# Gate and up products by turns into two banks, in the up phases of a two-layer encoder step

**Profile.** One profiled execution on the slowest core, in us unless ns is written; L12 is line 12 of the kernel. 1 busy time (PEld: TensorE's weight loads), 2 busy tenths in 40 slices (PEclk: granted clock), 3 DMA queues, 4 the chain that ended last, 5 costly groups with the idle time before them and its releaser, 6 DMA issues.

```text
span 1187.0 us, 23338 instructions
## 1 busy us (share of the span) xinstructions
PE 1171.9 (99%) x8992; PEld 1163.4 (98%) x8992; DVE 793.3 (67%) x1175; ACT 583.4 (49%) x862; POOL 155.5 (13%) x190
## 2 busy tenths in 40 slices
PE   9999999999999999999999999999999999999996
PEld 9999999999999999999999999999998999999996
DVE  7665655677768666565886655556989856655566
ACT  6444444466645444434564443434795544443353
POOL 0000011212232000012220000111307300000122
PEclk9999999999999999999999999999999999999998
DMA  6555444743345454354464454445453654444542
GB/s 240 180 175 166 141 160 150 272 141 107 107 156 189 162 177 161 130 168 167 155 212 149 170 177 140 150 160 189 150 166 124 202 180 151 172 155 143 173 146 97
DMA packets 37645, 193.22 MB, mean 163 GB/s; under 512 B 4017, under 2 KB 6209, under 8 KB 26065
## 3 DMA queue, kind: packets, MB, share of 16 engines
q1 hardware_dynamic: 35968, 186.81, 46.9%
q0 software_dynamic: 1040, 4.51, 1.0%
q10 hardware_dynamic: 576, 1.05, 0.3%
HBM read 188.78 MB, written 3.58 MB: 162 GB/s over the span
## 4 chain that ended last, share of the span: by engine, by line
PE 93%; DVE 4%; ACT 2%; DMA 1%; issue 1%; SPq 0%; DVEq 0%; ACTq 0%
PE bank L1189 30%; PE bank L1190 30%; PE bank L1191 30%; PE bank L1222 1%; DVE w_lo L797 1%; DMA raw<-in_up 1%; DVE conv L931 1%; DVE u_ext L944 0%; ACT w_hi L518 0%; PE bank L1236 0%; PE bank L1206 0%; PE bank L1238 0%; DVE conv L960 0%; PE bank L1250 0%; PE bank L1263 0%
## 5 line engine op out<-in xcount | busy, mean ns | idle before, releaser
L518 ACT ACTIVATE w_hi<-raw 128x1024 fp32r<-128x1024 f32 (+2 forms) x410 | 370.7, 927 | 341.4 <-PE bank L1191 328.2
L797 DVE TENSOR_TENSOR w_lo<-raw,w_hi 128x1024 fp32r<-128x1024 f32 (+2 forms) x410 | 449.4, 1114 | 79.2 <-ACT w_hi L518 77.2
L1189 PE MATMUL bank<-xg_hi,w_hi 128*128 128x288 f32 x1536 | 456.6, 297 | 0.6 <-DVE w_lo L828 0.4
L1190 PE MATMUL bank<-xg_lo,w_hi 128*128 128x288 f32 x1536 | 453.3, 295 | 0.0
L1191 PE MATMUL bank<-xg_hi,w_lo 128*128 128x288 f32 x1536 | 451.1, 294 | 0.0
L1189 PEld LDWEIGHTS bank<-xg_hi,w_hi 128*128 128x128 f32 x1536 | 288.8, 188 | 1.7 <-issue 1.1
L1191 PEld LDWEIGHTS bank<-xg_hi,w_lo 128*128 128x128 f32 x1536 | 289.1, 188 | 0.0
L1190 PEld LDWEIGHTS bank<-xg_lo,w_hi 128*128 128x128 f32 x1536 | 288.3, 188 | 0.4
L1189 PE MATMUL bank<-h_hi,w_hi 128*128 128x288 f32 x704 | 208.0, 295 | 0.0
L1190 PE MATMUL bank<-h_lo,w_hi 128*128 128x288 f32 x704 | 207.7, 295 | 0.0
L1191 PE MATMUL bank<-h_hi,w_lo 128*128 128x288 f32 x704 | 206.6, 294 | 0.0
(11 more groups left out here) (188 smaller groups left out, 1272.4 us busy)
## 6 DMA issues: line engine op xcount, KB each, us to landing
raw<-in_up SPq DMA_DIRECT2D x85, 1024.0 KB, 4.8
raw<-in_down SPq DMA_DIRECT2D x64, 704.0 KB, 4.0
raw<-in_qkv SPq DMA_DIRECT2D x24, 512.0 KB, 4.6
raw<-in_ple SPq DMA_DIRECT2D x16, 640.0 KB, 3.8
raw<-in_lru_in SPq DMA_DIRECT2D x12, 512.0 KB, 4.7
raw<-in_lru_o SPq DMA_DIRECT2D x8, 640.0 KB, 3.8
raw<-in_wo SPq DMA_DIRECT2D x4, 1024.0 KB, 5.2
raw<-in_lru_g SPq DMA_DIRECT2D x8, 512.0 KB, 5.2
```

Of the source, the lines that this page charges most:

```text
L518: nc.scalar.activation(w_hi[slot][:, cols], raw[slot][:, cols], ACT.Copy).then_inc(w_hi_done, 1)
L797: nc.vector.tensor_tensor(w_lo[slot][:, cols], raw[slot][:, cols], w_hi[slot][:, cols].bitcast(F32), ALU.subtract).then_inc(w_lo_done, 1)
L1189: nc.tensor.matmul(out, w_hi[slot][:, cols], hi[:, k, 0:width], start=start, stop=False)
L1190: nc.tensor.matmul(out, w_hi[slot][:, cols], lo[:, k, 0:width], start=False, stop=False)
```

**Old kernel.**

| what | value |
|---|---|
| median of 3 runs | 1189.72 us (1189.6 to 1190.09) |
| the profiled execution: its time, its span | 1188.74 us, 1187.0 us |
| TensorE busy | 1171.9 us, 99% of the span |
| VectorE, ScalarE, GpSimd busy | 793.3, 583.4, 155.5 us |
| DMA, mean over the span | 163 GB/s |
| chain of work that ended last | PE 93%, DVE 4%, ACT 2%, DMA 1%, issue 1% |

**Reference program.**

```python
def swiglu(x, w_gate, w_up, w_down):
    return (jax.nn.silu(x @ w_gate) * (x @ w_up)) @ w_down

def layer_forward(x, p_i, norm_g, w1g, w1u, w1d, w2g, w2u, w2d, w_pe, w_pg, mix):
    x = x + 0.5 * swiglu(rmsnorm(x, norm_g[0]), w1g, w1u, w1d)
    y, st = mix(rmsnorm(x, norm_g[1]))
    x = x + y
    x = x + 0.5 * swiglu(rmsnorm(x, norm_g[2]), w2g, w2u, w2d)
    x = x + (p_i @ w_pe) * jax.nn.sigmoid(rmsnorm(x, norm_g[3]) @ w_pg)
    return x, st
```

**Modification.** In every group of the up phases but group 0, the products take turns between the two outputs: for each chunk k and each of the three parts, first the gate's bank and then the up output's. The wait for the second half of the low weights (`parts + 2`) stands ahead of the group's first product; it stood ahead of tile 8 of 16 (`part_a`). In group 1 of the first phase the mean stays after the first 18 products.

```diff
@@ -1399,6 +1399,20 @@
                         if phase is not PHASES[0]:
                             mean(stage)
                         return
+                    if kind == "up":
+
+                        pe.wait_ge(w_lo_done, parts + 2)
+                        for k in range(KD):
+                            if phase is PHASES[0] and turn is None and n == 1 and k == MEAN_AT // 2:
+                                mean(0)
+                            for w, x_part in ((w_hi, 0), (w_hi, 1), (w_lo, 0)):
+                                for o in range(2):
+                                    cols = slice((o * KD + k) * P, (o * KD + k + 1) * P)
+                                    last = nc.tensor.matmul(pair[o], w[slot][:, cols], xg[x_part][:, k, :],
+                                                            start=k == 0 and w is w_hi and x_part == 0,
+                                                            stop=k == KD - 1 and w is w_lo)
+                        last.then_inc(tiles_done, 1)
+                        return
                     for o, (out, operand, ks, opens, closes) in enumerate(outs):
                         if kind == "qkv" and o == 1 and n > 1:
                             pe.wait_ge(pair_free, phase.first_pair + (n if n > 2 else 1))
```

**Effect.** Slower: a run takes 0.61% more time than it did.

The changed kernel took 1197.50 us (median of 4 runs, 1195.91 to 1198.03), the kernel before 1189.81 us (4 runs, 1189.6 to 1190.09): a ratio of 1.0061, 95% interval 1.0049 to 1.0074, 7.7 us slower by the medians. The profiled execution took 1197.86 us with a span of 1196.1 us, 9.1 us more than the span before.

The account below looks back on a forecast made before the run. The prediction took TensorE to bound the kernel where the change acts. Late low weights at the phase openings added 3.4 + 0.2 + 0.9 = 4.5 us to 1189.7, giving 1194.2 us, range 1192.0 to 1195.8.

Parts of the forecast that it names:

- TensorE bounds the kernel, so a late start is carried to the end: First up phase: TensorE busy in all of a 100 us stretch at full clock; no idle time later to swallow delays.
- Group 1 of the first phase starts 4.2 us later and saves 0.8 us of waiting for the mean: +3.4: First phase opening: group 1 waits for its second half of low weights, done near 18.75 us; net +3.4 us.
- The sum ended there, with every product at 131.7 ns: Whole kernel: product step stays at 131.7 ns, full clock; loss is 3.4 + 0.2 + 0.9 = 4.5 us.
- Group 3's low weights come 0.2 us late: First phase, group 3: the later mean delays its second half of low weights to about 0.2 us after its start: +0.2.
- 0.45 us each at the second and third up phase, where the low weights come later than TensorE: Group 1 openings at 366.2 and 608.6 us; second half of low weights done at 366.63 and 609.01: +0.45 us each.
- Turns between banks count as 0: Up groups: nothing seen by which turns between two banks shorten or lengthen the weight-swap step, so 0 us.
- The forecast's way to a faster kernel: 4,032 products at 120 ns instead of 131.7 give 47 us back, about 1147 us; chance of over 0.2% faster 0.07.

**Why the prediction was right in direction and too low.**

Main cause: moving the wait for the up output's low weights to the head of the group made TensorE idle for 4.1 us ahead of group 1 of the first phase, and its clock fell to half in that idle time. The change in that one group alone took 1195.63 us against the 1190.48 us of the kernel before in the same series, and with the old order kept in group 1 of every up phase the kernel took 1190.84 us. With only the wait moved and every product in its old place it took 1197.41 us.

The forecast was 1194.2 us, range 1192.0 to 1195.8; the time was 1197.50 us. Its steps:

- *TensorE bounds the kernel, so a late start is carried to the end.* Right: the delay of the opening is still in the span, at 9.1 us with the later terms.
- *Group 1 of the first phase starts 4.2 us later and saves 0.8 us of waiting for the mean: +3.4.* Right. Right behind the last product of group 0 it would have started at 14.81 us; it started at 19.08, 4.27 later. Less 0.8 it is 3.5 us.
- *The sum ended there, with every product at 131.7 ns.* This step failed: the forecast priced an idle time of 4 us by its length and left out what it does to the clock. The granted clock was 0.50 from 19 to 25 us, where two products took 0.48 us in place of 0.26. VectorE's first row on the outputs of group 3 (`gate_in`, 35.18 us before, 41.65 after) is 6.47 us later; less 3.5 us of late start, and 0.26 us by which this execution's first product was late anyway (8.36 against 8.10 us), 2.7 us are the clock's. With TensorE kept at work through the wait on a spare bank, the clock stayed at 1.00 and the time was 1194.97 us, 2.5 us less: near the 1194.2 us forecast without this term.
- *Group 3's low weights come 0.2 us late.* They did not: none of the three waits for low weights is there. The forecast let these subtractions move as far as the group's start. They follow `rstd`, VectorE's reciprocal behind the mean, which in the kernel before began only when VectorE was through with three subtractions ahead of it, at 20.98 us, though its input was ready at 19.91; so a later mean moves them by less. With TensorE kept at work through the wait, at full clock, they came 2.25 us later than before (29.75 against 27.50 us) and `gate_in` of group 3 came 4.13 us later (39.31 against 35.18); in the changed kernel it is 4.36 and 6.47 us.
- *0.45 us each at the second and third up phase, where the low weights come later than TensorE.* The place was right, the size low. The waits are 0.42 and 0.44 us, but from the mean's first row to the third product behind it there are now 373.72 - 372.24 = 1.48 us, against 366.46 - 365.64 = 0.82 before; in the third phase 1.45 against 0.76. That is 0.7 us each, more than the wait by itself. With only the wait moved it is 1.48 us as well (373.89 - 372.41), so the excess comes with the wait and not with the turns; that the overlap of the products around the wait is lost too is the likely reason, which no run shows.
- *Turns between banks count as 0.* Nearly right: 6.356 in place of 6.347 us a group, 9 ns for 48 products, 0.7 us over some 80 groups. With only the wait moved the group stayed at 6.347 us, so this part is the turns'. The forecast's way to a faster kernel, a shorter step from one product to the next by turns, did not come: the step is 6.356 / 48 = 132.4 ns.

From these terms the difference of the profiled spans is made: 0.3 + 3.5 + 2.7 + 1.4 + 0.7 = 8.6 of 9.1 us. A second fall of the clock near 909 us, under the last heading, adds 0.7 us; the sum is then 9.3, 0.2 too much.

The page "TensorE: Matmul & The Clock Gate" of the Trainium skill says (Part 1) that the array's clock has two levels, 1.2 GHz when cold and 2.4 GHz when busy; these traces agree, with 0.50 and 1.00 in the stretches. Its section "HAM oscillation" says that a wait between groups of products can throw the array back to the low clock, so that the next group starts cold; the trace agrees, with group 1 started at 0.50 after the 4.1 us wait, and the run with that wait filled, at 1.00, shows that the idle time is what did it. Read with that section, the forecast's own 4.2 us of idle time would have carried a second term.

**What to carry to other kernels.**

Interleaving two outputs makes a group need the second half of its weights at its start and not at its middle: look at the phase openings, where that half is made last, rather than at the steady groups, of which none waited for it. The wait stood ahead of the first product, while in this order the up output's low weights are first read by the sixth; a kernel with the wait there was not run. Price an idle time of TensorE twice, once by its length and once by the stretch behind it that may run at half clock. Where the wait itself can't be shortened, work on a spare bank during it took about 2.5 us of 7.7 back.

**What was not expected of the hardware.**

An idle time of 0.64 us in the kernel before, ahead of the mean in group 1, left the clock at 1.00; the 4.1 us here took it to 0.50 for 6 us after the work began again.

A second, shorter fall came much later, in the stretch where TensorE waits for the recurrent block's output. The stretch after, and a stretch of that passage before, in which PE is idle for 1.9 of 4 us:

```profile
906.00:912.00 6.00, 4.12 (x18) 3.41 (x18) 6.00 (x10) 3.90 (x8) 6.00 (x10) 0.76 0.21 85
```

```profile
898.00:902.00 4.00, 2.11 (x12) 1.44 (x11) 4.00 (x7) 2.41 (x5) 4.00 (x7) 1.00 0.28 111
```

The change touches nothing there. VectorE's rows, before and after, on either side of the fall:

```profile
906.34 1.24 DVE L937 TENSOR_TENSOR y_lo<-hidden,y_hi 128x288 fp32r<-128x288 f32 x2
913.03 0.82 DVE L820 SCALAR_TENSOR_TENSOR x_res<-bank,x_res 128x288 f32<-128x288 f32 x2 [1.19 <-PE bank L1191]
```

```profile
914.59 1.25 DVE L937 TENSOR_TENSOR y_lo<-hidden,y_hi 128x288 fp32r<-128x288 f32 x2
922.00 0.82 DVE L820 SCALAR_TENSOR_TENSOR x_res<-bank,x_res 128x288 f32<-128x288 f32 x2 [1.57 <-PE bank L1191]
```

Their delay grows from 8.25 to 8.97 us, by 0.7 us. The kernel with only the wait moved, the one with the wait filled and the one with one changed group show the fall too (0.78, 0.72 and 0.78 in the same 906 to 912 us). The kernel with the old order in group 1, which comes to this passage only 0.8 us later than before, keeps 1.00 through it. What sets the fall off is not shown. The numbers speak against an early delay alone: with the wait filled, four of five executions, at 1194.24 to 1195.18 us still over 3 us behind the kernel before, have a clock of 0.997 over the whole span, as the trace before has, and only the profiled fifth has 0.995. The fourteen executions of the kernel before that ran beside them show 0.993 to 0.997, so the clock can fall further without the change as well; where it fell in them, no trace shows.

The order of banks hardly matters: at full clock two products into two banks in turn took 0.26 us, as two into one bank did (2 x 131.7 ns).
